# Seven half products for eight in the feed-forward down products, with x kept in DRAM and added to by accumulating DMA

**Profile.** The page is one execution under the profiler, slowest core; times in us unless marked ns, Lnnn a source line. Parts: engine busy times, 40 slices in busy tenths (PEclk is TensorE's granted clock), DMA queues, the critical chain, the costliest instruction groups (busy, mean ns, idle before and its releaser), DMA issues.

```text
span 2818.2 us, 45099 instructions
## 1 busy us (share of the span) xinstructions
PE 2779.2 (99%) x18344; PEld 2658.4 (94%) x18344; DVE 1535.7 (54%) x2136; ACT 803.0 (28%) x1462; POOL 146.9 (5%) x114
## 2 busy tenths in 40 slices
PE   8999999999999999999999999999999999999999
PEld 8889969979997999999999999986899999999999
DVE  6543453454345577445554475458557654455544
ACT  3231132123113333222332242126323322233221
POOL 0000000000000100000000012125320000000000
PEclk9999999999999999999999999999999999999999
DMA  3232042122114111111111112230011111121112
GB/s 136 76 111 62 31 150 66 45 86 91 61 45 143 38 45 49 38 47 58 52 48 34 53 56 79 67 98 17 23 45 42 50 45 41 45 60 48 45 41 91
DMA packets 91237, 173.18 MB, mean 61 GB/s; under 512 B 9936, under 2 KB 15312, under 8 KB 90448
## 3 DMA queue, kind: packets, MB, share of 16 engines
q1 hardware_dynamic: 89200, 166.10, 18.8%
q10 hardware_dynamic: 1920, 5.41, 0.9%
HBM read 142.54 MB, written 25.56 MB: 60 GB/s over the span
## 4 chain that ended last, share of the span: by engine, by line
PE 92%; DVE 4%; ACT 1%; DMA 1%; issue 1%; POOL 0%; SPq 0%; ACTq 0%; DVEq 0%; POOLq 0%
PE ps L1692 60%; PE ps L1951 20%; PE ps L1830 2%; PE ps L1843 1%; PE ps L1732 1%; DVE wlo L1003 1%; PE ps L2156 1%; PE ps L2167 1%; PE ps L2183 1%; DMA s<-in_state_in 1%; PE ps L1818 1%; PE ps L1872 1%; PE ps L1785 1%; PE ps L1803 0%; DVE x L1041 0%
## 5 line engine op out<-in xcount | busy, mean ns | idle before, releaser
L1041 DVE TENSOR_TENSOR x<-ps,x 128x1056 f32<-128x1056 f32 x168 | 211.1, 1256 | 511.2 <-PE ps L1692 511.1
L1692 PE MATMUL ps<-ahi,whi 128*128 128x352 f32 x1920 | 414.9, 324 | 3.4 <-DVE x L1041 3.4
L1692 PE MATMUL ps<-alo,whi 128*128 128x352 f32 x1920 | 415.5, 324 | 0.0
L1692 PE MATMUL ps<-ahi,wlo 128*128 128x352 f32 x1920 | 412.1, 323 | 0.0
L1692 PE MATMUL ps<-hhi,whi 128*128 128x352 f32 x1824 | 400.3, 328 | 10.2 <-DVE hlo L1011 8.5
L1692 PE MATMUL ps<-hlo,whi 128*128 128x352 f32 x1824 | 396.5, 326 | 0.0
L1692 PE MATMUL ps<-hhi,wlo 128*128 128x352 f32 x1824 | 393.3, 324 | 0.0
L774 ACT CAST whi<-wraw 128x512 fp32r<-128x512 f32 x252 | 156.1, 619 | 628.7 <-PE ps L1692 440.1
L1692 PEld LDWEIGHTS ps<-ahi,whi 128*128 128x128 f32 x1920 | 325.3, 188 | 5.9 <-issue 5.7
L1692 PEld LDWEIGHTS ps<-ahi,wlo 128*128 128x128 f32 x1920 | 328.1, 189 | 0.0
L1692 PEld LDWEIGHTS ps<-alo,whi 128*128 128x128 f32 x1920 | 326.6, 187 | 0.0
(11 more groups left out here) (224 smaller groups left out, 3394.5 us busy)
## 6 DMA issues: line engine op xcount, KB each, us to landing
wraw<-in_weights SPq DMA_DIRECT2D x424, 256.0 KB, 2.6
s<-in_state_in SPq DMA_DIRECT2D x32, 512.0 KB, 4.1
out_state_s<-s SPq DMA_DIRECT2D x32, 512.0 KB, 3.9
zr<-z_a ACTq DMA_DIRECT2D x40, 132.0 KB, 2.4
x<-in_xT SPq DMA_DIRECT2D x8, 528.0 KB, 8.4
rope_tab<-in_tables SPq DMA_DIRECT2D x4, 1056.0 KB, 5.2
out_yT<-x SPq DMA_DIRECT2D x8, 528.0 KB, 2.7
out_state_p<-s_ret SPq DMA_DIRECT2D x4, 512.0 KB, 4.1
```

The source lines that it names most:

```text
L1041: dve.tensor_tensor(blocks(x[:, k, :]), bank_set(m), blocks(x[:, k, :]), ALU.add).then_inc(mt_free, 1)
L1692: mm = pe.matmul(ps[:, 3 * (m % 2) + t, 0:TB], a[:, slot, w], b[:, s * KG + k, t * TB:(t + 1) * TB], start=(first and j == 0), stop=(last ...
```

**Timings so far.**

| what | before |
|---|---|
| median of 3 runs | 2819.89 us (2818.08 to 2822.18) |
| profiled execution, its own time | 2820.02 us |
| its span in the trace | 2818.2 us |
| TensorE matmul (PE) busy | 2779.2 us, 99% |
| VectorE (DVE) busy | 1535.7 us, 54% |
| ScalarE (ACT) busy | 803.0 us, 28% |
| GpSimd (POOL) busy | 146.9 us, 5% |
| chain that ended last | PE 92%, DVE 4%, ACT 1%, DMA 1% |
| HBM read, written | 142.54 MB, 25.56 MB |

**Reference program.**

```python
def sq_relu_mlp(h, w_up, w_down):          # h: tokens x 1024, w_up: 1024 x 4096, w_down: 4096 x 1024
    a = jax.nn.relu(h @ w_up)
    return (a * a) @ w_down

for i in range(DEPTH):                     # DEPTH = 2
    ...
    xp = xp + sq_relu_mlp(rms_norm(xp, norm_ffn[i]), ffn_w_up[i], ffn_w_down[i]).astype(xp.dtype)
    xs = xs + sq_relu_mlp(rms_norm(xs, norm_ffn[i]), ffn_w_up[i], ffn_w_down[i]).astype(xs.dtype)
```

**Modification.** Chunks 1 to 6 of both networks make the down product in two groups of seven half products, each 256 features deep into 256 output features for half of the tokens. The differences that this needs are made by VectorE: of the squared blocks, of the weight quarters, and once of the blocks of x. The tiles of x in SBUF are stored to DRAM in that form after chunk 0 and loaded back during chunk 7; their place in SBUF holds the squared blocks (whole), staged results and the forms of the squares (ta). A result is taken out of PSUM to a stage by ScalarE (keep_down) or added to a stage by VectorE (add_kept), and GpSimd issues a DMA that adds the stage to x in DRAM. Chunks 0 and 7 keep the eight whole products. The core of the diff:

```diff
+        whole = at("whole", o_x, [P, 4, HT], F32)
+        ta = [tuple(at(f"ta{i}_{part}", o_x + (2 + 2 * i + j) * TT, [P, 2, HT], F32R)
+                    for j, part in enumerate(("hi", "lo"))) for i in range(3)]
...
+            def save_x(f, q):
+
+                sp.wait_ge(x_formed, 4 * f + 2 * (q + 1))
+                sp.dma_start(yT[:, 4 * q:4 * q + 4, :], x[:, 4 * q:4 * q + 4, :]).then_inc(x_saved[q], 16)
+
+            def load_x(f, k):
+
+                n = (FFC - 2) * (f + 1)
+                if k == 0:
+                    sp.wait_ge(slab_used, part_base(FFC - 1, f))
+                    sp.wait_ge(u_added, 16 * n)
+                    sp.wait_ge(sb_added, 16 * n)
+                    sp.wait_ge(r_added, 48 * n)
+                    sp.wait_ge(sa_added, 48 * n)
+                sp.dma_start(x[:, k, :], yT[:, k, :]).then_inc(x_back[k // 4], 16)
+
...
+            def add_to_x(f):
+
+                def add(block, tile, sem):
+
+                    pool.dma_start(block, tile, accum_op=ALU.add).then_inc(sem, 16)
+
+                for c in range(1, FFC - 1):
+                    for q in range(2):
+                        if c == 1:
+                            pool.wait_ge(x_saved[q], 16 * (f + 1))
+                        pool.wait_ge(act_kept, order(c, f, 8, 4 * q + 2))
+                        if q:
+                            add(down_block(yT, q, 0), r[:, :, :], r_added)
+                        else:
+                            add(down_block(yT, q, 0), whole[:, 0:2, :], sa_added)
+                        pool.wait_ge(act_kept, order(c, f, 8, 4 * q + 3))
+                        if q:
+                            add(down_block(yT, q, 3), whole[:, 0:2, :], sa_added)
+                        else:
+                            add(down_block(yT, q, 3), r[:, :, :], r_added)
+                        pool.wait_ge(dve_kept, order(c, f, 6, 3 * q + 3))
+                        if q:
+                            add(down_block(yT, q, 1), whole[:, 2:4, :], sb_added)
+                        else:
+                            add(down_block(yT, q, 1), u_stage, u_added)
+                        pool.wait_ge(act_kept, order(c, f, 8, 4 * q + 4))
+                        if q:
+                            add(down_block(yT, q, 2), r[:, :, :], r_added)
+                        else:
+                            add(down_block(yT, q, 2), whole[:, 0:2, :], sa_added)
+
             pool.memset(q_sel[:, :], 0.0).then_inc(qsel_zero, 1)
             sum_squares(1)
+            add_to_x(0)
...
+            def keep_down(c, f, d):
+
+                q, j = divmod(d, 7)
+                act.wait_ge(slab_used, part_base(c, f) + (UP_PARTS + d + 1))
+                if j == 0 and q == 0:
+                    act.wait_ge(mt_free, mt_chunk(c, f) + 4)
+                    out = u
+                elif j == 0:
+                    act.wait_ge(t_lo, order(c, f, 6, 6))
+                    out = whole[:, 2:4, :]
+                elif d == 2:
+                    act.wait_ge(t_whole, order(c, f, 8, 7))
+                    out = whole[:, 0:2, :]
+                elif d == 3:
+                    act.wait_ge(t_lo, order(c, f, 6, 4))
+                    act.wait_ge(b_lo, block_count(c, f, 2, 0))
+                    out = r
+                elif d in (6, 10):
+                    act.wait_ge(sa_added, order(c, f, 48, 16 if d == 6 else 32))
+                    out = whole[:, 0:2, :]
+                else:
+                    act.wait_ge(r_added, order(c, f, 48, 16 if d == 9 else 32))
+                    out = r
+                act.copy(quarters(out), bank_half(d)).then_inc(act_kept, 1)
+
...
+            def sum_down(c, f, q, i):
+
+                base = part_base(c, f) + 7 * q
+                raw = [wraw[:, s, :] for s in range(RING)]
+                loads = 16 * (group(c, f) + (q + 1))
+                if i:
+                    dve.wait_ge(w_summed, sums(c, f, q, i))
+                if i == 0:
+                    dve.wait_ge(w_in[1], loads)
+                    dve.wait_ge(w_in[2], loads)
+                    dve.wait_ge(w_lo, base + (-5 if q == 2 else -2))
+                    ins = dve.tensor_tensor(w_sum[:, 0, :], raw[1], raw[2], ALU.add)
+                elif i == 1:
+                    dve.wait_ge(w_in[0], loads)
+                    dve.wait_ge(w_lo, base + (-4 if q == 2 else -1))
+                    ins = dve.tensor_tensor(w_sum[:, 1, :], w_sum[:, 0, :], raw[0], ALU.subtract)
+                elif i == 2:
+                    ins = dve.tensor_tensor(raw[1], raw[0], raw[1], ALU.subtract)
+                else:
+                    dve.wait_ge(w_in[3], loads)
+                    dve.wait_ge(w_lo, base + 1)
+                    ins = dve.tensor_tensor(raw[0], raw[3], w_sum[:, 1, :], ALU.subtract)
+                ins.then_inc(w_summed, 1)
+
+            def difference(f, q, upper):
+
+                low, high = (down_block(x, q, 2), down_block(x, q, 3))
+                if upper:
+                    return dve.tensor_tensor(high, down_block(x, q, 1), high, ALU.subtract)
+                return dve.tensor_tensor(low, high, low, ALU.subtract)
+
+            def form_x(f, q, mt):
+
+                dve.wait_ge(mt_free, mt)
+                for upper in (False, True):
+                    difference(f, q, upper).then_inc(x_formed, 1)
...
                         dve.wait_ge(b_lo, block_count(c, f, q, 0) - 1)
+                    elif q:
+                        dve.wait_ge(t_whole, order(c, f, 8, 4))
+                    else:
+                        if isinstance(c, int) and c == 1:
+                            dve.wait_ge(x_saved[0], 16 * (f + 1))
+                        if began:
+                            dve.wait_ge(r_added, order(c, f, 48, 0))
+                            dve.wait_ge(sa_added, order(c, f, 48, 0))
+                            dve.wait_ge(sb_added, order(c, f, 16, 0))
                     relu_block(q, 0, half_banks(0)).then_inc(r_done, 1)
...
+                def down_form(q, i):
+
+                    if i == 0:
+                        dve.wait_ge(b_sq, block_count(c, f, q, 3) + 1)
+                        dve.wait_ge(r_done, block_count(c, f, q, 3) + 1)
+                    elif i > 1:
+                        dve.wait_ge(t_whole, order(c, f, 8, 4 * q + i))
+                    if i == 3:
+                        dve.wait_ge(b_lo, block_count(c, f, q, 3))
+                    out, first, second = ((r[:, 1, :], whole[:, 3, :], whole[:, 1, :]),
+                                          (r[:, 0, :], whole[:, 3, :], whole[:, 0, :]),
+                                          (whole[:, 3, :], whole[:, 1, :], r[:, 0, :]),
+                                          (whole[:, 2, :], whole[:, 3, :], whole[:, 2, :]))[i]
+                    dve.tensor_tensor(out, first, second, ALU.subtract).then_inc(t_whole, 1)
+
+                def down_form_lo(q, i):
+
+                    if i == 0:
+                        dve.wait_ge(b_hi, block_count(c, f, q, 3) + 1)
+                    else:
+                        dve.wait_ge(t_hi, order(c, f, 6, 3 * q + i))
+                    hi, lo, source = ((ta[2][0][:, q, :], ta[2][1][:, q, :], r[:, 1, :]),
+                                      (ta[0][0][:, q, :], ta[0][1][:, q, :], r[:, 0, :]),
+                                      (ta[1][0][:, q, :], ta[1][1][:, q, :], whole[:, 3, :]),
+                                      (ahi[:, 2 * q, HT:TOK], alo[:, 2 * q, HT:TOK], whole[:, 2, :]))[i]
+                    dve.tensor_tensor(lo, source, f32(hi), ALU.subtract).then_inc(t_lo if i else b_lo, 1)
+
+                def add_kept(d):
+
+                    q, j = divmod(d, 7)
+                    tile = whole[:, 2:4, :] if q else u
+                    dve.wait_ge(slab_used, base + (UP_PARTS + d + 1))
+                    if j == 1:
+                        dve.wait_ge(act_kept, order(c, f, 8, 4 * q + 1))
+                    else:
+                        dve.wait_ge(dve_kept, order(c, f, 6, 3 * q + j - 3))
+                    dve.tensor_tensor(quarters(tile), bank_half(d), quarters(tile), ALU.add).then_inc(dve_kept, 1)
 
                 for e in (1, 2):
                     split_part(c, f, e)
+                if not plain:
+                    for q in range(2):
+                        e = 7 * q + LEAD
+                        if q:
+                            block12(0)
+                        split_part(c, f, e)
+                        sum_part(c, f, q, 2)
+                        if q:
+                            square_lo(0, 2)
+                        split_part(c, f, e + 1)
+                        if q:
+                            down_form(0, 0)
+                            down_form(0, 1)
+                        split_part(c, f, e + 2)
+                        sum_part(c, f, q, 3)
+                        second(q)
+                        if q:
+                            down_form(0, 2)
+                            down_form(0, 3)
```

(129 more changed lines are left out.)

179 lines of the change are left out of this document (138 added, 41 removed).

**After the run.** Run time went up by 4.0%.

The change makes the kernel slower: 2929.47 us (2928.71 to 2934.77, 4 runs) against 2819.05 us before, a ratio of 1.0398 with a 95% interval of 1.0386 to 1.041. That is 110 us more, where the forecast was 25 us less.

The account below looks back on a forecast made before the run. TensorE was taken as the bound in chunks 1 to 6: 81 us gained there, less 48 for VectorE's stall and 8 around x, gave 25 us gained. Predicted 2794 us, 2766 to 2845 for 8 in 10; faster 0.71.

Parts of the forecast that it names:

- the sum: Whole kernel: 81 us gained on TensorE, less 48 for VectorE's stall and 8 around x, makes 25 us gained.
- the last transfer of a chunk: Chunk's end: the last accumulating transfer has about 11 us before holding the next chunk's first block; a plain store lands in 2.7.
- its way to slower: Accumulating transfers: GpSimd's issuing or slow landing takes 20 us, twelve times 9 us more, 2902 us; slower in all 0.23.
- The gain on TensorE: Down products: fourteen half products of 2.84 us replace eight whole of 5.81, 6.7 us less per chunk, 81 over twelve.
- VectorE's stall: Down part: the fourth product waits for its difference's low part and a bank-freeing add, about 4 us per chunk, 48 in all.
- The ends: Either end of both networks' series: x's differences, store and load cost about 4 us each, 8 us together.

**Why the prediction was wrong.**

**The main cause.** The change is slow because of GpSimd's accumulating transfers, each of 256 rows and 272 packets. Each one leaves only when the one before has landed, 6.2 us apart, and the last of a chunk lands about 19 us after its stage is ready, where the next chunk's first block needs it. With the transfers left out the kernel took 2839.4 us for 2929.5, so they cost 90 us. With x in DRAM in blocks, so that the same bytes went as 128 longer rows, it took 2842.0 us, and with the same 256 rows cut into two transfers 2851.0 us.

**The step that failed: the transfers stand in the sum with nothing, because "the last transfer of a chunk has, by my estimate, about 11 us before it holds the next chunk's first block".** The time allowed was about right: VectorE came to that block 9.1 us after the stage was ready (2344.6 to 2353.7). What the sum took for granted was that the transfer would keep to it, judged beside a plain store of as many bytes that landed in 2.7 us. One transfer lands in 5.9 us, which would have been enough; eight that can't overlap were not. They close a loop of their own: in one chunk the first issue stood at 2409.2 us, the eighth at 2456.9, and the next chunk's first at 2508.3. That step is 99.1 us, the longest; the ten steps from chunk to chunk are 93.2 to 99.1 us, 96.5 in the mean. A chunk before took 87.6 us (from the last add into x at 2463.4 us to the next chunk's at 2551.1), and with x in blocks, where the issues are free, 88.8. The difference to that, 7.7 us in twelve chunks, is 92 us, about what the transfers cost.

The forecast named this as its way to slower, at 2902 us with 20 us for the last landing. That was what happened, 27 us short. The transfers themselves cost less than the 108 us put on them there, 90 us; what fell short was the sum below, as the kernel without them takes 2839 us and not 2794. TensorE's part of the loss is 63 us idle in the up parts (12 times, 5.3 us in the mean), and half clock (1.2 GHz for 2.4) behind some of these gaps: the 5 us from 2370 us on, without a gap, have 32 matmuls for 43.

**The gain on TensorE: 81 us forecast, 65 us there.** The half product's 2.84 us were read off two neighbouring operations of VectorE. In the kernel before, the first of them comes again seven products later, and the last adds into x of two chunks give a chunk's length (start us, us, operation, idle before):

```profile
2463.44 1.26 DVE L1041 TENSOR_TENSOR x<-ps,x 128x1056 f32<-128x1056 f32 x1 [3.35 <-PE ps L1692]
2551.05 1.26 DVE L1041 TENSOR_TENSOR x<-ps,x 128x1056 f32<-128x1056 f32 x1 [3.35 <-PE ps L1692]
2580.46 0.70 DVE L1416 TENSOR_TENSOR u<-u,ps 128x528 f32<-128x528 f32 x1 [1.09 <-PE ps L1951]
```

Over seven products it is 20.55 / 7 = 2.94 us (2559.91 to 2580.46), so fourteen take 41.1 us for 46.5 and give 5.4 us per chunk, 65 us in twelve. The half products of the down part take 2.9 us as well.

**VectorE's stall: 4 us per chunk forecast, 6.6 us there.** That VectorE's list would hold TensorE was right; the size was not. With x in blocks, so without slow issues, a chunk took 88.8 us, 6.6 us over its 28 half products (28 x 2.94 = 82.2). The longest wait stood at the second down product and not at the fourth, as a chain over two engines: ScalarE stood 8.6 us before a cast that waits for VectorE's weight sums, with the squares that VectorE needs queued behind it. TensorE lost 3.1 us there, about 1.7 us to the half clock behind it (0.89 and 0.54 in two windows of 3 us) and 1.1 us at the eighth down product. The half clock seems to add little of its own here: with the transfers left out a chunk took 88.7 us as well, and in it the clock stayed at 1.00 behind the same gap. The time stood in a wait of 1.67 us at the fourth product instead, the place that the forecast named (two gaps of TensorE, then the windows behind the first: length, busy us and count of PE, PEld, DVE, ACT and POOL, granted clock, DMA share, GB/s):

```profile
2345.54 0.75 PE L2334 MATMUL ps<-ahi,whi 128*128 128x264 f32 x4 [2.57 <-DVE r L1719]
2353.24 0.76 PE L2334 MATMUL ps<-ta_hi,whi 128*128 128x264 f32 x4 [1.67 <-DVE u L1769]
2345.50:2348.50 3.00, 2.96 (x24) 2.97 (x25) 2.98 (x5) 2.24 (x4) 0.00 (x0) 1.00 0.17 22
2348.50:2351.50 3.00, 3.00 (x26) 2.85 (x24) 2.93 (x6) 2.52 (x5) 0.00 (x0) 1.00 0.18 71
```

**About half of that stall is order, not work.** With the transfers out of both, moving operations within VectorE's and ScalarE's lists, and no others, took the kernel from 2839.4 to 2803.2 us. With x in blocks of single rows and this order the change gains: 2804.4 us, 0.5% under the kernel before, where a chunk takes 85.4 us for 87.6.

**The ends: 8 us forecast.** In that faster kernel the first network's chunk 1 waits 2.1 us at its start, and in its last chunk one add into x comes 2.6 us late, behind the differences that restore x. Twice that is 9 us, about what was allowed. With these sizes the sum is 65 - 79 - 9, a loss of 23 us where it had a gain of 25: 2842 us without slow issues, as was measured with x in blocks.

**What to carry to other kernels.**

A new kind of transfer that has no row in the profile should be priced as a train, by how far apart its issues can follow, and not by one landing; where its landing frees a buffer, the train closes a loop that has a period of its own. Fewer and longer rows, or transfers split so that several fit in flight, took 87 and 78 us off here without a change to bytes or sums. And when an engine that is busy 70% of the time (VectorE was, 62.7 of 90 us) holds another up, look first at the order of its list and at which casts wait in front of its operands. Work given to GpSimd instead came back here as longer operations of VectorE, up to 1.84 us for 0.70, and the kernel was 14 us slower.

**What the runs showed of the hardware.**

- An accumulating DMA of 128 x 2 rows of 2112 bytes is 272 packets on GpSimd's queue, the plain store of the same rows 144. The Trainium skill's DMA: Bandwidth & Descriptors (section SWDGE vs HWDGE vs iDMA) has accumulation tied to GpSimd's software path. Here all 96 are on the software queue, but so are the plain stores that GpSimd issues, so no run shows that they have to be.
- Accumulating transfers of 272 packets went one at a time: each of the 77 issues that waited for nothing else came 0.26 to 0.34 us after the landing of the one before. Of those of 144 packets two or three were under way together. What the queue counts no run shows.
- While GpSimd adds in SBUF, VectorE's operations on two SBUF operands went from 0.70 to as much as 1.84 us, one with an operand in PSUM stayed at 0.69, and GpSimd's own 128x528 took 1.7 us.
- TensorE's granted clock was 0.61 and 0.70 in the two windows of 5 us at and behind the end of an idle gap of 6.6 us. Behind a gap of 2.56 us it was 0.54 in one window of 3 us with x in blocks, and behind one of 2.57 us with the transfers left out it stayed at 1.00. Behind gaps of 0.6 and 1.2 us it stayed at 1.00.
